# Rows of the modulation moved within up stages, and two FFN down groups as seven products per quad

**Trace summary.** How to read it: one execution, slowest core, us unless ns; L and a number is a source line. 1 busy time by engine, 2 the same in 40 slices (tenths; PEclk the granted TensorE clock), 3 DMA queues, 4 the chain that set the end, 5 groups by cost and what they waited for, 6 DMA issues and landing times. The chain is left out here.

```text
span 1737.4 us, 23695 instructions
## 1 busy us (share of the span) xinstructions
PE 1713.6 (99%) x9000; PEld 1431.2 (82%) x9000; DVE 1254.3 (72%) x1869; ACT 685.2 (39%) x1051; POOL 120.1 (7%) x182
## 2 busy tenths in 40 slices
PE   9999999999999999999999999999999999999998
PEld 8777777888888888888898989887767889898987
DVE  7866555766666676877886868678675887777766
ACT  5236544322222253234544343344534453434341
POOL 0000000011011000100200000002000010000001
PEclk9999999999999999999999999999999999999999
DMA  7321112666566533653264646431411336364541
GB/s 253 106 97 38 43 55 67 199 207 229 193 206 229 193 110 112 234 179 118 63 178 126 183 131 185 166 121 49 139 49 40 107 94 172 98 170 107 163 167 49
DMA packets 67299, 235.77 MB, mean 136 GB/s; under 512 B 7808, under 2 KB 9984, under 8 KB 67008
## 3 DMA queue, kind: packets, MB, share of 16 engines
q1 hardware_dynamic: 46800, 161.24, 27.4%
q0 software_dynamic: 20112, 72.62, 15.2%
q10 hardware_dynamic: 288, 0.59, 0.1%
HBM read 231.55 MB, written 2.10 MB: 134 GB/s over the span
## 5 line engine op out<-in xcount | busy, mean ns | idle before, releaser
L1347 DVE TENSOR_TENSOR w_lo<-w_raw,w_hi 128x1024 fp32r<-128x1024 f32 x307 | 375.2, 1222 | 104.8 <-ACT w_hi L925 98.0
L925 ACT ACTIVATE w_hi<-w_raw 128x1024 fp32r<-128x1024 f32 x307 | 322.3, 1053 | 308.7 <-PE psum L2270 142.7
L2268 PE MATMUL psum<-h_hi,w_hi 128*128 128x512 f32 x1056 | 411.8, 390 | 0.0
L2269 PE MATMUL psum<-h_lo,w_hi 128*128 128x512 f32 x1056 | 410.9, 389 | 0.0
L2270 PE MATMUL psum<-h_hi,w_lo 128*128 128x512 f32 x1056 | 410.8, 389 | 0.0
L2268 PEld LDWEIGHTS psum<-h_hi,w_hi 128*128 128x128 f32 x1056 | 198.3, 188 | 41.7 <-issue 0.5
L2270 PEld LDWEIGHTS psum<-h_hi,w_lo 128*128 128x128 f32 x1056 | 198.2, 188 | 41.3
L2269 PEld LDWEIGHTS psum<-h_lo,w_hi 128*128 128x128 f32 x1056 | 198.3, 188 | 41.3 <-issue 0.5
L1358 DVE SCALAR_TENSOR_TENSOR ada_raw<-ada_raw,c_row 128x1024 f32<-128x1024 f32 x112 | 136.0, 1219 | 5.8 <-DMA ada_raw<-in_ada 5.8
L2268 PE MATMUL psum<-hid_hi,w_hi 128*128 128x512 f32 x344 | 133.8, 389 | 0.0
L2269 PE MATMUL psum<-hid_lo,w_hi 128*128 128x512 f32 x344 | 133.8, 389 | 0.0
(11 more groups left out here) (376 smaller groups left out, 2875.5 us busy)
## 6 DMA issues: line engine op xcount, KB each, us to landing
w_raw<-in_wstream SPq DMA_DIRECT2D x283, 512.0 KB, 4.1
ada_raw<-in_ada POOLq DMA_DIRECT2D x112, 512.0 KB, 4.0
w_diff<-in_wstream SPq DMA_DIRECT2D x12, 512.0 KB, 5.8
w_raw<-in_wstream POOLq DMA_DIRECT2D x12, 512.0 KB, 5.5
w_diff<-in_wstream POOLq DMA_DIRECT2D x12, 512.0 KB, 5.4
x<-in_xT SPq DMA_DIRECT2D x8, 256.0 KB, 5.4
outT<-x SPq DMA_DIRECT2D x16, 128.0 KB, 1.8
con<-in_consts SPq DMA_DIRECT2D x1, 1032.0 KB, 9.5
```

The costliest lines, as they stand in the source:

```text
L925: act.activation(w_hi[:, slot, :], w_raw[:, slot, :], ACT.Copy).then_inc(whi_done, 1)
L1347: dve.tensor_tensor(w_lo[:, slot, :], w_raw[:, slot, :], w_hi[:, slot, :].bitcast(F32), ALU.subtract).then_inc(wlo_done, 1)
L2268: pe.matmul(bank, w_hi[:, slot, w], hi[:, ra + k, :], start=k == 0, stop=False)
L2269: pe.matmul(bank, w_hi[:, slot, w], lo[:, ra + k, :], start=False, stop=False)
```

**Starting point.**

| what | value |
|---|---|
| time, median of 3 | 1738.35 us (1738.01 to 1739.17) |
| profiled execution, time | 1739.29 us |
| profiled execution, span | 1737.4 us |
| TensorE busy | 1713.6 us (99%) |
| VectorE busy | 1254.3 us (72%) |
| ScalarE busy | 685.2 us (39%) |
| GpSimd busy | 120.1 us (7%) |
| granted TensorE clock, mean | 0.997 |

**Reference program.**

```python
# first block (lam, rope and the two attentions left out)
g = jnp.einsum('bsd,df->bsf', h2, w_gate[l])
u = jnp.einsum('bsd,df->bsf', h2, w_up[l])
x = x + jnp.einsum('bsf,fd->bsd', jax.nn.silu(g) * u, w_down[l])
...
# second block, for l in range(2)
mod = c_act @ ada_w[l] + ada_b[l]
sh_m, sc_m, g_m, sh_f, sc_f, g_f = jnp.split(mod, 6, axis=-1)
...
y = jnp.square(jax.nn.relu(h @ mlp_up_w[l])) @ mlp_down_w[l]
x = x + g_f[:, None, :] * rmsnorm_2(y, norm_g[l, 3])
```

**Modification.** Rows are spread over all blocks but the last two of an up stage that a quads stage follows. The first two FFN down groups become quads stages that add to `x`, so the gate-and-up stages before them form pairs; `pair_sum` has a second place, in the memory of `y`, for them. Each quads stage of the FFN and of the first MLP takes two rows, one per quad behind the product U_D. The rows are dealt anew: the FFN's up stages take 13, 20, 13 (before 12, 16, 12, and 12, 12 in its down stages), the first MLP's 0, 8, 8, 7 (before 0, 4, 4, 7). The weights of the two down groups are laid out for quads.

```diff
         if evac == "gateup":
-            inc.update(gate=nblk // 2, hi=nblk // 2, rhs=nblk // 2)
+            parts = nblk // 4 * 3 if about.get("paired") else nblk // 2
+            inc.update(gate=nblk // 2, hi=parts, rhs=parts, pair=nblk // 4 if about.get("paired") else 0)
...
-            gemm("gateup", 4, "h", h, kouter=AHEAD, summed=summed)
-            gemm("gateup", 12, "h", h, f0=2, rows=12)
+            gemm("gateup", 4, "h", h, kouter=AHEAD, summed=summed, paired=True)
+            gemm("gateup", 12, "h", h, f0=2, rows=13, paired=True)
         else:
-            gemm("gateup", 2 * nk, "h", h, rows=(0, 16, 12)[g])
+            gemm("gateup", 2 * nk, "h", h, rows=(0, 20, 13)[g], paired=g == 1)
         if g == 2:
             take("g_m0", "r_m0")
-        gemm("acc", 8, "hid", hid, nk=nk, dst="x", first=False, sq=False, twin=g == 2, rows=(12, 12, 0)[g])
+        if g < 2:
+            quads(hid, False, "x", 2)
+        else:
+            gemm("acc", 8, "hid", hid, nk=nk, dst="x", first=False, sq=False, twin=True)
...
-                quads(hid, g == 0)
+                quads(hid, g == 0, rows=down[g])
...
-    mlp(h, (0, 4, 4, 7), (0, 0, 0, 0), "g_kv", "g_m1", "r_m1", fore=1, old="r_f0", paired=(0, 1, 2))
+    mlp(h, (0, 8, 8, 7), (2, 2, 2, 0), "g_kv", "g_m1", "r_m1", fore=1, old="r_f0", paired=(0, 1, 2))
...
-        pair_sum = at("pair_sum", [P, 3, HALF], F32, ss_at)
+        pair_sum_mlp = at("pair_sum", [P, 3, HALF], F32, ss_at)
+        pair_sum_ffn = at("pair_sum_ffn", [P, 3, HALF], F32, y_at)
...
                 if s.get("ahead"):
-                    upto = s["at"]["ada"] + s.get("rows", 0) * (s["nblk"] - AHEAD) // s["nblk"]
+                    upto = s["at"]["ada"] + s.get("rows", 0) * (s["nblk"] - AHEAD) // (s["nblk"] - 2)
                     for v in range(done, upto):
                         pool.wait_ge(ada_used, v - 1)
                         load(v, v % 2)
...
+                    if s["rows"] and u == U_D:
+                        weighted(s["at"]["ada"] + Q, s["at"]["ada"] + Q + 1)
...
+                            if s.get("paired"):
+                                val = scratch[:, t.b // 2 % 2, :]
+                                dve.wait_ge(rhs_ready, at_["rhs"] + t.b // 4 * 3)
+                            else:
+                                dve.wait_ge(rhs_ready, at_["rhs"] + f)
...
-                            lo_of(f)
+                            if not s.get("paired"):
+                                lo_of(f)
+                            elif t.b % 4 == 3:
+                                dve.wait_ge(gu_done, at_["gate"] + f + 1)
+                                pair_sums(s, at_["pair"] + t.b // 4)
+                                pair_lo(s, at_["hi"] + t.b // 4 * 3, (f + s.get("f0", 0)) // 2)
...
-                    weighted(at_["ada"] + t.b * rows // s["nblk"], at_["ada"] + (t.b + 1) * rows // s["nblk"])
+                    over = s["nblk"] - 2 if s.get("ahead") else s["nblk"]
+                    weighted(at_["ada"] + min(t.b, over) * rows // over, at_["ada"] + min(t.b + 1, over) * rows // over)
...
-        push(tiles(f["w_down"][0][c * P:(c + nk) * P]))
+        down = f["w_down"][0][c * P:(c + nk) * P]
+        push(tiles(down)) if c == 16 else push_quads(down)
```

More of the change, by code:

```diff
@@ L162, in values, with quads @@
         add("values", dict(n=1, vs=0 if at == 3 else 1, o=4 if at == 3 else 0), group=group, slot=at, rhs="h")
-    def quads(hid, first, dst="y"):
-        add("quads", dict(n=QUADS * QUAD, o=QUADS * QUAD + REST, quad=QUADS), r0=hid, first=first, dst=dst)
+    def quads(hid, first, dst="y", rows=0):
+        add("quads", dict(n=QUADS * QUAD, o=QUADS * QUAD + REST, quad=QUADS, ada=rows), rows=rows, r0=hid, first=first, dst=dst)
     def filler(nblk, chunks, nk, nout, **about):
@@ L447, in build @@
         y_at = place[0]
+        y_at = place[0]
         y = sb("y", [P, DT, S])
@@ L758, in build, with pair_sum_of @@
         rise_sq = [scratch[:, i, :] for i in (0, 1, 3, 4)]
+        def pair_sum_of(s):
+            return pair_sum_ffn if s["evac"] == "gateup" else pair_sum_mlp
         def last_of(unit, n):
@@ L925, in split_hi, with pair_hi @@
                 act.activation(w_hi[:, slot, :], w_raw[:, slot, :], ACT.Copy).then_inc(whi_done, 1)
-            def pair_hi(p, i):
+            def pair_hi(s, p, i):
                 act.activation(hid_hi[:, 2 * i + 1, :], scratch[:, 1, :], ACT.Copy).then_inc(hi_done, 1)
@@ L932, in pair_hi @@
                 act.wait_ge(pair_step, 4 * p + 4)
-                act.activation(sums_hi[:, :, i, :], pair_sum[:, :, :], ACT.Copy).then_inc(hi_done, 1)
+                act.activation(sums_hi[:, :, i, :], pair_sum_of(s)[:, :, :], ACT.Copy).then_inc(hi_done, 1)
             def gemm(s, last):
@@ L995, in step @@
                         act.activation(gate, gate, ACT.Silu).then_inc(gate_done, 1)
-                    if evac == "gateup" and t.j % 2 == 1:
+                    if evac == "gateup" and s.get("paired"):
+                        if t.b % 4 == 3:
+                            act.wait_ge(gu_done, at_["gate"] + t.b // 2 + 1)
+                            pair_hi(s, at_["pair"] + t.b // 4, (t.b // 2 + s.get("f0", 0)) // 2)
+                    elif evac == "gateup" and t.j % 2 == 1:
                         act.wait_ge(gu_done, at_["gate"] + t.of(2) + 1)
@@ L1014, in step @@
                                 act.wait_ge(bank_free, BANKS + t.o + 1)
-                                pair_hi(at_["pair"] + t.b // 2, t.b // 2)
+                                pair_hi(s, at_["pair"] + t.b // 2, t.b // 2)
                             return
@@ L1439, in put, with pair_sums @@
                                              op1=ALU.mult).then_inc(bank_free, 1)
-            def pair_sums(p):
+            def pair_sums(s, p):
                 b11, b12, b21, b22 = (scratch[:, i, half_of(h)] for i in range(2) for h in range(2))
-                g3, g2, g4 = (pair_sum[:, i, :] for i in range(3))
+                g3, g2, g4 = (pair_sum_of(s)[:, i, :] for i in range(3))
                 dve.tensor_tensor(g3, b22, b12, ALU.subtract).then_inc(pair_step, 1)
@@ L1453, in pair_sums, with pair_lo @@
                 dve.scalar_tensor_tensor(out=g4, in0=g2, scalar=-1.0, in1=b21, op0=ALU.mult, op1=ALU.subtract).then_inc(pair_step, 1)
-            def pair_lo(hi_at, i):
+            def pair_lo(s, hi_at, i):
                 for part, (lo, val, hi) in enumerate(((hid_lo[:, 2 * i + 1, :], scratch[:, 1, :], hid_hi[:, 2 * i + 1, :]),
                                                       (hid_lo[:, 2 * i, :], scratch[:, 0, :], hid_hi[:, 2 * i, :]),
-                                                      (sums_lo[:, :, i, :], pair_sum[:, :, :], sums_hi[:, :, i, :]))):
+                                                      (sums_lo[:, :, i, :], pair_sum_of(s)[:, :, :], sums_hi[:, :, i, :]))):
                     dve.wait_ge(hi_done, hi_at + part + 1)
@@ L1479, in of_tiles @@
                 def of_tiles(Q, i, h):
-                    return y[:, 4 * Q + i:4 * Q + i + 3:2, half_of(h)]
+                    return (x if s["dst"] == "x" else y)[:, 4 * Q + i:4 * Q + i + 3:2, half_of(h)]
                 def evacuate(Q, u, o):
@@ L1648, in step @@
                             dve.wait_ge(out_done, t.o + 1)
-                            dve.wait_ge(rhs_ready, at_["rhs"] + f)
+                            if s.get("paired"):
[3 more added lines that the diff above has]
+                                dve.wait_ge(rhs_ready, at_["rhs"] + f)
                             dve.tensor_tensor(val, bank, rstd[:, :], ALU.mult).then_inc(bank_free, 1)
@@ L1661, in step @@
                             dve.wait_ge(bank_free, BANKS + t.o + 1)
-                            pair_sums(at_["pair"] + i)
-                            pair_lo(at_["hi"] + 3 * i, i)
+                            pair_sums(s, at_["pair"] + i)
+                            pair_lo(s, at_["hi"] + 3 * i, i)
                     elif evac == "relu2":
```

**Predicted.** The prediction took TensorE, busy 99% of the span, to bound the kernel: 1738.35 - 5.6 (saved work) + 1.6 (MLP waits) + 6.5 (FFN waits) = 1740.9, set at 1740.0 us; range 1733 to 1745.

**After the run.** Slower: a run takes 1.3% more time than it did.

The changed kernel takes 1761.68 us (median of 4 runs, 1759.68 to 1764.05) against 1738.18 us before: 23.5 us slower. The ratio is 1.0133, with a 95% interval from 1.0119 to 1.0146. The profiled execution took 1762.64 us, with a span of 1760.9 us.

What follows compares the result with a forecast made beforehand.

Steps and rivals of the forecast that it cites:

- the saved work: FFN's two down groups as quads: 40.3 us a group in place of 43.0, about 5.6 us saved in both.
- 5.0 of today: Waits of TensorE before the change at quads starts in the middle MLP's second and third group: 3.0 + 2.0 us.
- 1.6 more in the MLP: MLP's two quads entries: last pair about 2.3 us later, 3.3 us of waits a group in place of 2.5.
- 6.5 in the FFN: New waits at the FFN's two quads entries, which had none: 2.5 us for the first, 4 us for the second.
- late rows would hold VectorE: Two rows behind the accumulating weight loads, third block from the end: last pair comes about 2.3 us later.
- 3.3 us for each of the MLP's two entries: TensorE's forecast wait at the quads starts of the MLP's second and third group, in place of 2.5 us.
- 2.5 and 4 us for the FFN's: TensorE's forecast waits at the FFN's first and second quads entries, where there had been none.
- The rows were set to be there where the one row of the kernel before was: MLP up stage: first row expected at the same 952.2, second some 2.5 us later, an estimate.
- the loads to stay where they were: Up stages: the two accumulating weight loads ahead of the rows were taken not to move; no size given.
- the FFN's third block from the end: No pair there, so VectorE waits longer for rows; 2.5 us taken for the first stage, 4 for the second.
- The strongest way to the other side: Rows in time, middle MLP waits 2 us, FFN 1 us, time 1731; faster by over 0.2% had chance 0.27.
- taking the row from behind the last pair saves waits of its size: Up stage's last two blocks get no row, which takes a row of 1.22 us out from behind the last pair.

**Why the prediction was wrong.**

**The main cause.** The changed kernel is 23.5 us slower, 1761.7 us against 1738.2, because the last two rows of each up stage ahead of a quads stage are issued behind both accumulating weight loads. They are there 6.1 to 6.4 us after their issue, while VectorE, which goes by its program, stands still for them ahead of the last pair of hidden tiles, and TensorE waits for that pair. With those two rows issued between the two accumulating loads and nothing else changed, the kernel took 1736.0 us: 25.7 us came back, VectorE's wait for rows fell from 34.0 to 14.5 us and TensorE's for the last pair from 23.8 to 8.8.

**The sum as measured.** TensorE's waits at the four entries to quads stages grew from 5.0 to 26.9 us, by 21.9 us. With small matmuls on constants in those waits, which hold the clock and leave the pair as late, the kernel took 1753.0 us, so the low clock behind them costs 8.7 us. Against them stands the saved work; what is left for it is 21.9 + 8.7 - 23.5 = 7.1 us.

**The steps that failed.** The prediction added 13.1 us of waits at the entries (5.0 of today, 1.6 more in the MLP, 6.5 in the FFN); 26.9 were measured, 13.8 more. And it let a wait cost its own length, so that its sum had no term at all for the clock, which cost 8.7 us. The two together are 22.5 us; the forecast of 1740.0 was 21.7 us too low, as the saved work was some 1 to 2 us more than forecast.

**How the waits were mis-sized.** That late rows would hold VectorE, and through it the last pair and TensorE, was right. The prediction took 3.3 us for each of the MLP's two entries (measured 5.5 and 4.7), and 2.5 and 4 us for the FFN's (7.2 and 9.5). What the traces show in place of its steps:
- The rows were set to be there where the one row of the kernel before was, 4.5 us ahead of the entry, and the second 2.5 us later. In the changed kernel both come together: 2.0 us ahead of the FFN's first entry, 0.3 us behind its second, 1.3 and 2.1 us ahead of the MLP's.
- The prediction took the loads to stay where they were; they moved nearer to the entry. Ahead of the MLP's second group, the plain load to which the first accumulating one adds was issued 23.2 us ahead of the entry in the kernel before, and 19.5 us in the changed one: its buffer comes free when VectorE has made a low part, for which it waited 1.4 us before and 5.1 us after. In the changed kernel a row that had itself waited 1.3 us for its load stands right ahead of that low part in VectorE's program.
- That the FFN's third block from the end has no pair to fill the time, and that in its second stage GpSimd's queue waits for a row to be used, the prediction named but priced too low. VectorE needed the row at 355.6 and waited 6.4 us ahead of the first entry, and 7.5 us ahead of the second.
- What VectorE owes after the rows was counted without two things: in the FFN, ScalarE must first do the activation of the late gate and only then splits the weights, which holds VectorE for 1.65 us more, and at the second FFN entry the weights' low part came late too, 2.3 us of TensorE's wait.

**The clock.** Behind waits of 4.7 to 7.2 us the granted clock was 0.50, and the next 3.5 to 5.7 us of matmuls ran at it; with the clock held the same kernel was 8.7 us faster. The Trainium skill, "TensorE: Matmul & The Clock Gate", section "What's actually happening", says that the array is at 1.2 GHz by default and that activity lifts it to 2.4; this case's trace agrees, with 0.50 granted behind the waits and 1.00 later on.

**The gain was nearly right.** The prediction said that two groups of 336 matmuls of 256 columns in place of 192 of 512 save 5.6 us; its own terms, 43.0 less 40.3 twice, give 5.4. In the trace VectorE's evacuations of products are 2.88 us apart (24 matmuls), 40.3 us for 14 products, and a plain block of 24 takes 10.88 / 2 = 5.44 us, 43.5 us for eight. That makes 6.4 us for two groups, beside the 7.1 that the balance above leaves.

**Of the range.** 1733 to 1745 us gave the late rows 4 us more than the sum did, and the forecast was set 0.9 us below the sum with no term for it. One landing was known from the trace, and the sum was built on it in three more places where the loads start at other times; the range did not allow for that. The strongest way to the other side was rows in time, 3 us of waits and 1731 us. With the rows nearly in time the kernel took 1736.0, with 8.8 us of waits.

**The rule itself.** The prediction said that taking the row from behind the last pair saves waits of its size, and that the rows nearer the late loads give more than that back. Alone in the kernel before, with 4 rows a stage, it gave 4.2 us (1733.9 against 1738.1) and left 0.7 us of the 5.0 us of waits. With the 13, 20, 8 and 8 rows of the changed kernel spread over all blocks again, it took 1756.9 us, 4.8 us less than with the rule. So it is no good or bad rule: in these runs it paid where the row behind the weight sums was there when VectorE got to it, and cost where two rows were late. The rule alone was also some 2 us faster than the whole change with its rows issued between the loads: at the FFN's entries 6.0 us of waits were left in that run, beside the 6.4 us that its quads save by the trace.

**What to carry to other kernels.**

When small, movable work is placed in an engine's program, look at when its data are issued, not only at whether the engine has time: a queue that waits for one load to land ahead of the next delays all behind it, and an engine that works in order turns a row of 1.2 us into a hold of 3.4 to 7.5 us. Here the place of two row loads in each of four stages was worth 25.7 us, four times the 6.4 us that the change was to save. Ask too what the added work puts back: here the loads that the rows stand behind started 3.7 us nearer to the entry. And price a wait of TensorE with the slow work behind it: here 21.9 us of new waits cost 8.7 us more in clock. Last, try the parts of a change by themselves: the moved rows alone gave 4.2 us, the whole change at its best 2.1.

**What was not expected of the hardware.**

- One call of a matmul of f32 operands, 128x128 by 128 columns, appears as two matmuls in the trace: 56 calls made 112, 0.113 us each. The small fp32r matmuls of the kernel's products have one record each.
- A wait of 4.1 us was followed by a short dip of the clock (0.75 over 6 us), waits of up to 1.9 us in the same run by none.
- Matmuls of 256 columns at half clock did not take twice as long: 0.120 us start to start at 1.00, 0.213 us at 0.50, with the weight loads busy all of the time in both (2.00 of 2.00 us). By that, the 20.0 us at half clock (5.5, 5.7, 3.5 and 5.3 us behind the four entries) should cost 8.7 us (an estimate), where twice as long would make it 10.0. The measured 8.7 us fits, but the runs spread too far to tell the two apart. Why the factor is below two no run shows.
